# Attention scores in two stacked passes instead of three, with k split right behind the logarithm

**Trace summary.** The page is one execution under the profiler, slowest core; times in us unless marked ns, Lnnn a source line. Parts: engine busy times, 40 slices in busy tenths (PEclk is TensorE's granted clock), DMA queues, the critical chain, the costliest instruction groups (busy, mean ns, idle before and its releaser), DMA issues.

```text
span 1848.0 us, 29235 instructions
## 1 busy us (share of the span) xinstructions
PE 1807.9 (98%) x11704; PEld 1617.4 (88%) x11704; DVE 1398.8 (76%) x1324; ACT 931.5 (50%) x1099; POOL 534.8 (29%) x395
## 2 busy tenths in 40 slices
PE   6999999999999999999999999999999999999998
PEld 6999988888798999888999988888888888999886
DVE  7788886589887888855888895654777697889753
ACT  6455544356374555444545453424666475555342
POOL 3454402301023443001344410221443233443021
PEclk8999999999999999999999999999999999999999
DMA  8888642265567886436888843232332287886321
GB/s 227 189 202 196 156 137 92 80 165 143 124 151 182 208 190 162 130 96 137 187 194 190 204 126 102 80 92 69 92 86 74 69 194 171 212 187 168 113 84 46
DMA packets 230553, 263.51 MB, mean 143 GB/s; under 512 B 8036, under 2 KB 196528, under 8 KB 228416
## 3 DMA queue, kind: packets, MB, share of 16 engines
q1 hardware_dynamic: 179232, 195.58, 34.6%
q0 software_dynamic: 51120, 66.67, 22.4%
q10 hardware_dynamic: 112, 0.03, 0.0%
HBM read 241.27 MB, written 2.10 MB: 132 GB/s over the span
## 4 chain that ended last, share of the span: by engine, by line
PE 83%; DVE 6%; DMA 4%; ACT 3%; issue 2%; POOL 2%; DVEq 0%; ACTq 0%; POOLq 0%
PE ps L619 34%; PE ps L415 13%; PE ps L416 12%; PE ps L417 12%; PE ps L924 4%; DVE w_lo L1592 2%; DMA stage<-in_w_ffn_gate_dram 2%; PE ps L758 2%; DMA hid<-hid 2%; PE ps L772 1%; PE ps L955 1%; PE ps L961 1%; PE ps L975 1%; DVE rinv L1582 1%; POOL chain L2216 1%
## 5 line engine op out<-in xcount | busy, mean ns | idle before, releaser
L1592 DVE TENSOR_TENSOR w_lo<-stage,w_hi 128x1024 fp32r<-128x1024 f32 x264 | 429.4, 1638 | 40.4 <-ACT w_hi L1114 39.9
L619 PE MATMUL ps<-xs_hi,w_hi 128*128 128x256 f32 x2464 | 337.1, 278 | 14.4 <-ACT w_hi L1114 12.8
L619 PE MATMUL ps<-xs_hi,w_lo 128*128 128x256 f32 x2464 | 335.4, 277 | 4.7 <-DVE w_lo L1592 4.6
L619 PE MATMUL ps<-xs_lo,w_hi 128*128 128x256 f32 x2464 | 334.3, 277 | 2.6 <-DVE xs_lo L1803 1.9
L619 PEld LDWEIGHTS ps<-xs_hi,w_hi 128*128 128x128 f32 x2464 | 305.8, 188 | 18.7 <-issue 16.4
L619 PEld LDWEIGHTS ps<-xs_hi,w_lo 128*128 128x128 f32 x2464 | 304.7, 188 | 7.3 <-DVE w_lo L1592 7.1
L619 PEld LDWEIGHTS ps<-xs_lo,w_hi 128*128 128x128 f32 x2464 | 304.9, 188 | 3.6 <-DVE xs_lo L1803 2.5
L415 PE MATMUL ps<-xs_hi,w_hi 128*128 128x512 f32 x704 | 278.5, 396 | 0.2
L416 PE MATMUL ps<-xs_lo,w_hi 128*128 128x512 f32 x704 | 278.2, 395 | 0.0
L417 PE MATMUL ps<-xs_hi,w_lo 128*128 128x512 f32 x704 | 278.2, 395 | 0.0
L1114 ACT ACTIVATE w_hi<-stage 128x1024 fp32r<-128x1024 f32 x176 | 181.2, 1054 | 135.2 <-DMA stage<-in_w_ffn_gate_dram 81.8
(11 more groups left out here) (247 smaller groups left out, 2576.1 us busy)
## 6 DMA issues: line engine op xcount, KB each, us to landing
stage<-in_w_ffn_up_dram SPq DMA_DIRECT2D x88, 512.0 KB, 4.0
stage<-in_w_ffn_gate_dram SPq DMA_DIRECT2D x88, 512.0 KB, 5.7
stage<-in_w_ffn_down_dram SPq DMA_DIRECT2D x88, 512.0 KB, 3.8
chain<-in_w_ffn_gate_dram POOLq DMA_DIRECT2D x47, 512.0 KB, 7.5
stage<-in_w_ffn_gate_dram POOLq DMA_DIRECT2D x44, 512.0 KB, 7.9
chain<-in_w_ffn_up_dram SPq DMA_DIRECT2D x43, 512.0 KB, 6.4
w_lo<-stage POOLq DMA_DIRECT2D x12, 1024.0 KB, 7.5
stage<-in_w_qkv_dram SPq DMA_DIRECT2D x24, 512.0 KB, 4.6
```

The lines of the kernel that those rows point to most:

```text
L619: mm = pe.matmul(ps[:, bank + BANK_OF[item], t * HS:(t + 1) * HS], w[:, slot, (2 * k + t) * P:(2 * k + t + 1) * P], xs[:, PART_OF[item], k ...
L1592: dve.tensor_tensor(w_lo[:, slot, :], src, w_hi[:, slot, :].bitcast(F32), ALU.subtract).then_inc(item_lo_made, 1)
```

**Old kernel.**

| what | value |
|---|---|
| time, median of 3 runs | 1854.57 us (1848.87 to 1863.52) |
| time of the profiled execution | 1849.76 us |
| its span | 1848.0 us |
| TensorE busy | 1807.9 us (98%) |
| TensorE weight loads busy | 1617.4 us (88%) |
| VectorE busy | 1398.8 us (76%) |
| ScalarE busy | 931.5 us (50%) |
| GpSimd busy | 534.8 us (29%) |
| share of TensorE in the chain that ended last | 83% |
| mean granted TensorE clock | 0.996 |
| 64-row score matmuls (lines 415, 416, 417) | 64 of each, first at 1272.4 us, last at 1446.6 us |

**Reference program.**

```python
def rms_norm(x, g):
    xf = x.astype(jnp.float32)
    y = xf * lax.rsqrt(jnp.mean(xf * xf, axis=-1, keepdims=True) + EPS)
    return (y * g.astype(jnp.float32)).astype(x.dtype)

def stick_breaking_attention(q, k, v):
    ...
            z = jnp.einsum("bhtd,bhsd->bhts", qf, kblk.astype(jnp.float32)) * scale
            mask = (kj * Q_BLOCK + pos[None, :]) < (qi * Q_BLOCK + pos[:, None])
            log_keep = jnp.where(mask, -jax.nn.softplus(z), 0.0)
            suffix = lax.cumsum(log_keep, axis=3, reverse=True) - log_keep
            log_a = jax.nn.log_sigmoid(z) + suffix + log_rem[..., None]
            a = jnp.where(mask, jnp.exp(log_a), 0.0)
            acc = acc + jnp.einsum("bhts,bhsd->bhtd", a, vblk.astype(jnp.float32))
            return (log_rem + jnp.sum(log_keep, axis=-1), acc)
    ...

def stick_breaking_mixer(h, w_qkv, w_o):
    q, k, v = jnp.split(h @ w_qkv, 3, axis=-1)
    ...
    return stick_breaking_attention(q, k, v) @ w_o

def reference(x, ...):
    for l in range(2):
        x = x + 0.5 * swiglu(rms_norm(x, g_ffn1[l]), w_ffn1_gate[l], w_ffn1_up[l], w_ffn1_down[l])
        h = rms_norm(x, g_mix[l])
        if l % 2 == 0:
            x = x + conv_gating_mixer(h, ...)
        else:
            x = x + stick_breaking_mixer(h, w_qkv[0], w_o[0])
        x = x + 0.5 * swiglu(rms_norm(x, g_ffn2[l]), w_ffn2_gate[l], w_ffn2_up[l], w_ffn2_down[l])
    return rms_norm(x, g_final)
```

**Change tried.** The high part of q is kept twice per head, in both halves of the 128 partitions (`q_both`). The high part of k lies in the half of its head and its low part in the other half (`k_both`). So one matmul over 128 rows sums high by high and low by high, and a second one over 64 rows adds k's high part by q's low part. Per head there are 8 score matmuls, alternating between the two kinds, instead of 12 over 64 rows. ScalarE writes q's high part with four operations over 64 partitions and k's with two, where it was one over 128 each; VectorE's subtraction becomes two over 64 partitions. k's split (odd tiles) moves on ScalarE from behind the Exp of the probabilities to right behind the logarithm. On VectorE the subtraction for k stays behind the keep operation, and that for q moves behind the addition of the head's output.

```diff
--- before.py
+++ after.py
@@ -180,8 +180,9 @@
             a_lo = sb("a_lo", [P, CT, S], F32R, conv_scope)
         with ExitStack() as att_scope:
             qk_f = sb("qk_f", [P, S], scope=att_scope)
-            qk_hi = sb("qk_hi", [P, 2, 2, S], F32R, att_scope)
-            qk_lo = sb("qk_lo", [P, 2, 2, S], F32R, att_scope)
+            q_both = sb("q_both", [P, 2, 2, S], F32R, att_scope)
+            q_lo = sb("q_lo", [P, 2, S], F32R, att_scope)
+            k_both = sb("k_both", [P, 2, 2, S], F32R, att_scope)
             prob = sb("prob", [P, SCORES], scope=att_scope)
             prob_hi = sb("prob_hi", [P, SCORES], F32R, att_scope)
             prob_lo = sb("prob_lo", [P, SCORES], F32R, att_scope)
@@ -939,11 +940,11 @@
                 elif h == 0:
                     pe.wait_ge(v_lo_made, 2 * TT)
                 for b in range(TT):
-                    r = slice(r0, r0 + DH)
-
-                    mm = three(pe, zcols(h, b), qk_hi[r, j % 2, 1, b * P:(b + 1) * P],
-                               qk_lo[r, j % 2, 1, b * P:(b + 1) * P], qk_hi[r, j % 2, 0, b * P:S],
-                               qk_lo[r, j % 2, 0, b * P:S], start=(b < 3))
+                    r, keys = slice(r0, r0 + DH), slice(b * P, (b + 1) * P)
+                    pe.matmul(zcols(h, b), k_both[:, j % 2, h % 2, keys], q_both[:, j % 2, h % 2, b * P:S],
+                              start=(b < 3), stop=False, skip_group_check=True)
+                    mm = pe.matmul(zcols(h, b), k_both[r, j % 2, h % 2, keys], q_lo[r, j % 2, b * P:S],
+                                   start=False, stop=False, skip_group_check=True)
                 mm.then_inc(scores_summed, 1)
 
             def suffix(h):
@@ -1483,7 +1484,12 @@
 
             def split_proj(n):
                 act.wait_ge(proj_scaled, n + 1)
-                act.activation(qk_hi[:, (n // 2) % 2, n % 2, :], qk_f[:, :], ACT.Copy).then_inc(proj_hi_made, 1)
+                to = (k_both if n % 2 else q_both)[:, (n // 2) % 2]
+                if n % 2 == 0:
+                    act.activation(to[DH:P, 0, :], qk_f[0:DH, :], ACT.Copy)
+                    act.activation(to[0:DH, 1, :], qk_f[DH:P, :], ACT.Copy)
+                act.activation(to[0:DH, 0, :], qk_f[0:DH, :], ACT.Copy)
+                act.activation(to[DH:P, 1, :], qk_f[DH:P, :], ACT.Copy).then_inc(proj_hi_made, 1)
 
             def zall(h):
                 at = 3 * (h % 2) * 512
@@ -1513,12 +1519,14 @@
                     step(act.activation(keep[:, :], zall(h), ACT.Abs))
                     step(act.activation(keep[:, :], keep[:, :], ACT.Exp, scale=-1.0))
                     act.activation(keep[:, :], keep[:, :], ACT.Ln, bias=1.0).then_inc(log1p_made, 1)
+                    if h % 2 and h + 2 < HEADS:
+                        split_proj(h + 2)
                 if 1 <= h <= HEADS:
                     act.wait_ge(suffix_summed, h)
                     if h >= 2:
                         act.wait_ge(prob_lo_made, h - 1)
                     act.activation(prob[:, :], zall(h - 1), ACT.Exp).then_inc(prob_made, 1)
-                if h + 2 < HEADS:
+                if h % 2 == 0 and h + 2 < HEADS:
                     split_proj(h + 2)
                 if h >= 2:
                     act.wait_ge(att_summed, h - 1)
@@ -2054,8 +2062,11 @@
             def proj_low(n):
                 dve.wait_ge(proj_scaled, n + 1)
                 dve.wait_ge(proj_hi_made, n + 1)
-                dve.tensor_tensor(qk_lo[:, (n // 2) % 2, n % 2, :], qk_f[:, :],
-                                  qk_hi[:, (n // 2) % 2, n % 2, :].bitcast(F32), ALU.subtract).then_inc(proj_lo_made, 1)
+                for e, (r, other) in enumerate(((slice(0, DH), slice(DH, P)), (slice(DH, P), slice(0, DH)))):
+                    hi = (k_both if n % 2 else q_both)[r, (n // 2) % 2, e, :].bitcast(F32)
+                    to = k_both[other, (n // 2) % 2, e, :] if n % 2 else q_lo[r, (n // 2) % 2, :]
+                    ins = dve.tensor_tensor(to, qk_f[r, :], hi, ALU.subtract)
+                ins.then_inc(proj_lo_made, 1)
                 dve.wait_ge(proj_lo_made, n + 1)
 
             def zall(h):
@@ -2115,6 +2126,8 @@
                                       ALU.subtract).then_inc(keep_lo_made, 1)
                 if h >= 2:
                     add_o(h - 2)
+                if h % 2 == 0 and h + 2 < HEADS:
+                    proj_low(h + 2)
                 if 13 <= h < 17:
                     add_part(2 * (h - 13) + 1)
                 if 1 <= h <= HEADS:
```

**Forecast.** The prediction took TensorE to bound the attention loop: 1.0 us a head for added row-count changes less 0.59 for the saved pass, +0.4 a head, +6.5 us in all, giving 1862 us, range 1845 to 1874.

**After the run.** Run time went up by 0.53%.

The changed kernel is a little slower: ratio 1.0053 to the kernel before, 95% interval 1.0032 to 1.0075. The medians of 13 runs each are 1866.51 us (1859.72 to 1882.24) and 1855.43 us (1848.87 to 1863.52). The forecast of 1862 us and a small loss held; the price sits where it was looked for, with two smaller terms that the forecast had put at nothing. The two medians differ by 11.1 us (their quotient is 1.0060, inside the interval), while single executions of one kernel spread over 15 to 23 us. What follows is read from one profiled execution of each kernel, 1849.76 and 1859.72 us long, near the lower end of either spread.

The account below looks back on a forecast made before the run.

Parts of the forecast that it names:

- step 4: Attention loop: if changing between 128 and 64 rows were free, the time would fall to about 1845 us, under 1%.
- Step 1: Attention loop on TensorE: one of three score passes per head goes, 1280 columns, about 0.59 us a head, 9.4 us in all.
- Step 2: Scores on TensorE: four pairs of row-count changes a head instead of one, 0.33 us a pair, 1.0 us more a head.
- Step 3: Attention loop: added q and k split operations on ScalarE and VectorE fit into existing waits, adding nothing to the path.
- The strongest way to a clear slowdown: Scores on TensorE: each change costs the whole 0.37 us idle weight load, 1.6 us a head, 1880 us; over 1% slower: 0.13.

**Why the prediction was right, and what it missed.**

**The main cause.** The kernel became slower, ratio 1.0053 (1.0032 to 1.0075), because its score matmuls alternate between 128 and 64 contraction rows. TensorE then does not load the next weights under the running matmul, and each change costs 0.14 to 0.19 us. In the changed kernel a 64-row weight load started together with its own matmul, the load engine having stood idle for 0.37 us behind a 128-row matmul. With the same eight matmuls, the same operands and the same splits, but the row count changing twice a head and not eight times, the kernel took 1851.25 us, and the changed one 1866.51. Counted up to the second group of the suffix sums, a head took 1.85, 2.14, 2.52 and 3.32 us with 0, 2, 4 and 8 changes, and the whole loop of 16 heads 203.5, 202.4, 204.0 and 214.8 us; why the first three loops are so alike is said in step 4.

The Trainium skill, page "TensorEngine Tiling (Array Packing)", section "Key Properties", states that a change of the tiling mode, as against a mere change of tile, drains TensorE. The traces agree as far as they go: 128 and 64 rows over 128 columns are two such modes, and behind each switch the weights are loaded only as the matmul starts, 0.42 us in the chain for 512 columns where 0.236 is undisturbed. That the array is empty in between no row shows.

**Step 1: the saved pass.** Forecast: one of three passes goes, 1280 columns, about 0.59 us a head, since 128 stacked rows take no longer than 64. Right. With every matmul over 128 rows (and q's low part left out), two passes took 1.22 us, 0.61 each.

**Step 2: the price of alternating.** Forecast from one change each way in the trace before: 0.19 us into the 64 rows and 0.14 back, 0.33 a pair, three more pairs, 1.0 us a head. The mechanism was right and the size a little low. The way back had been read where it stands behind a matmul of 128 columns; five of the six added changes stand behind wider ones and cost 0.19 us in either direction, so the six cost about 5 x 0.19 + 0.14 = 1.09. Less the 0.61 of the saved pass that is 0.48; measured, the scores of a head went from 2.05 to 2.54 us of the chain, +0.49 for a forecast of +0.4.

**Step 3: the longer splits on ScalarE and VectorE stay off the path.** This failed, by little: the forecast put the term at nothing, and it is 1.7 us in the changed kernel. The prediction looked at waits inside the loop alone. Ahead of the loop nothing overlaps the split of the first q and k. Three more q copies on ScalarE (1.9 us), VectorE's second half of q's subtraction (0.7) and a second k copy (0.6) push the split of the next weights back by 3.4 us; TensorE waits 0.86 us for it and starts the loop 1.2 us later. Inside the loop, at head 13, TensorE waited 0.74 us for VectorE's addition of a first output part, where it had waited 0.25. With the split work of the change but the score matmuls of before, the loop was 1.4 us longer and the stretch ahead of it 1.2 us, about 2.6 us in all (ratio 1.003, 1.0003 to 1.0057).

**The sum.** In the changed kernel's own trace, 16 x 0.49 = 7.8 us in the scores and 0.5 us at head 13 make 8.3, and the loop is 8.1 us longer (214.8 for 206.7). With 1.2 us ahead of the loop and 0.7 us behind it, where the two kernels run the same instructions and whose cause stays open, that is the 9.9 us between the two spans, 1857.9 and 1848.0. The forecast had +6.5. The terms of the splits-only kernel and those of the change don't simply add: that kernel's weight loads wait 1.0 us in all for the low half of the projection's weights, and the changed one's never do, a slower TensorE hiding part of what the splits delay.

**Step 4: what free changes would give.** The prediction said about 1845 us, by TensorE's time alone. This failed too. The kernel with no change of rows took 1850.78 us, ratio 0.9981 (0.9957 to 1.0006), and the one with two changes 1851.25 us: at a head period of 11.57 us, against 11.80 before, the loop stops following TensorE, so that with no, two or four changes it is about equally long. The 2.17 us that VectorE waited for the logarithm looked like room, but with two changes two heads are closed by one chain through ScalarE, VectorE and GpSimd, 23.13 us long, with no TensorE in it. Leaving out most of the crosswise q copies shortened it to 22.79 us only; then GpSimd's masks and VectorE's subtractions close it. Which of them would have to move to gain more was not tried.

**The strongest way to a clear slowdown** was that each change costs the whole 0.37 us of idle weight load. It did not happen: the price in the chain is 0.19 us, about half of it, as part of that idle time lies under the matmul before.

**What to carry to other kernels.**

Before packing two half-height passes into one full-height pass, count how often the row count then changes between neighbouring matmuls, and read the price of one change from a place where the kernel already has one, with a matmul of like width ahead of it. Where results only accumulate, order the matmuls by form: here that alone turned a loss of 0.5% into no loss, with the ratio at 0.998 (0.9956 to 1.0003). When TensorE is sped up by less than the slack of every other engine, follow the chain once around the loop, not a single wait, to see how much of it can arrive.

**What was not expected of the hardware.**

- The price of a change does not depend on its direction, and depends on the matmul ahead of it rather than on the one behind. In the chain the matmuls behind a change took 0.42 us for 512 columns, 0.37 for 384 and 0.31 for 256, in either direction, each 0.19 above the undisturbed 0.23, 0.18 and 0.12. Where the matmul ahead had only 128 columns the price was some 0.14: 0.78 us for a group that takes 0.64 undisturbed, and 0.25 for a second matmul of 128 columns that takes 0.12.
- A ScalarE copy over 64 partitions took as long as one over 128: 630 ns for 64 x 512 and 620 ns for 128 x 512. VectorE's subtraction likewise: 686 ns and 693 ns. So an operation split by partitions costs twice as much; the prediction had reckoned with that, but not with what it does ahead of the loop.
